# One output write of an attention moved into the next attention, and two causal mask additions moved to other places on VectorE

### What is the reference?

```python
def hybrid_mixer(h, w_in, q_norm_g, w_q_up, kv_norm_g, w_uk, w_uv, w_o, pos, slopes, n_keep):
    proj = h @ w_in
    qa, kva, kr, dq, dk, dv, iq, ik, iw = jnp.split(proj, SPLIT_POINTS, axis=-1)
    out_a = mla_group(qa, kva, kr, q_norm_g, w_q_up, kv_norm_g, w_uk, w_uv, pos)
    out_b = dsa_group(dq, dk, dv, iq, ik, iw, slopes, n_keep)
    return jnp.concatenate([out_a, out_b], axis=-1) @ w_o
...
    # in dsa_group: the index score of every query and key, and its 64 largest entries
    rel = jax.nn.relu(jnp.einsum('bthd,bsd->bths', iqb, ik) * (IDX_DIM ** -0.5))
    score = jnp.einsum('bths,bth->bts', rel, iwb).astype(jnp.float32)
    score = jnp.where(key_idx[None, None, :] <= tq[None, :, None], score, -jnp.inf)
    _, sel = lax.top_k(score, n_keep)
...
    # after each mixer: residual, layer norm, a mixture of 16 experts, layer norm
    x = layer_norm(ALPHA * x + mix, ln1_g[l], ln1_b[l])
    ffn = grouped_moe(x, router_w, router_bias, w_gate[l], w_up[l], w_down[l])
```

### What was edited?

Three things. The write of the first attention's second half (`save(1)`) is no longer made between `selection` and the sparse attention; it comes after that attention's second unit on VectorE. All that uses the written heads comes one unit later: `turn_heads(0)` and `(1)` on TensorE at unit 2 instead of 1, `heads_high` on ScalarE at 2 and 3 instead of 1 and 2, `heads_low` on VectorE at 3 and 4 instead of 2 and 3. The two causal mask additions on the index score, made together behind the four copies into `k_t`, are made apart: the first half's inside the summing loop, the second half's behind the first attention's second `take`.

```diff
@@ ScalarE: heads_beside @@
-                    if i in (1, 2):
-                        heads_high(i - 1)
+                    if i in (2, 3):
+                        heads_high(i - 2)
@@ VectorE: attention @@
-            def attention(scale, col, sparse=False, before=None, after=None, at_end=None):
+            def attention(scale, col, sparse=False, before=None, after=None, at_end=None, save_later=False):
...
                 if at_end:
                     at_end()
+                units[0] += 2 * HEADS
+                if save_later:
+                    return save
                 save(1)
-                units[0] += 2 * HEADS
@@ VectorE: the mixer @@
                 w.next("idx_masked")
+
+                def causal(half):
+
+                    dst = score[:, half, 0:P * (half + 1)]
+                    tt(dst, dst, mask[:, half, 0:P * (half + 1)], ALU.add).then_inc(S["idx_masked"], 1)
+
                 for i in range(N_IDX):
                     idx_add(i)
+                    if i == IDX_HEADS:
+                        causal(0)
...
-                for half in range(HALVES):
-                    keys = P * (half + 1)
-                    dst = score[:, half, 0:keys]
-                    tt(dst, dst, mask[:, half, 0:keys], ALU.add).then_inc(S["idx_masked"], 1)
-                w.next("idx_masked", HALVES)
...
                 def largest(i):
                     half = i // HEADS
+                    if i % HEADS == 0:
+                        w.next("idx_masked")
...
                     nc.vector.match_replace(dst, best, dst, TAKEN).then_inc(S["vector_step"], 1)
+                    if i == 1:
+                        causal(1)
...
-                attention(SC_MLA, 0, before=largest, after=take, at_end=selection)
+                save_earlier = attention(SC_MLA, 0, before=largest, after=take, at_end=selection, save_later=True)
...
                 def heads_beside(i):
 
-                    if i in (2, 3):
-                        heads_low(i - 2)
+                    if i == 1:
+                        save_earlier(1)
+                    if i in (3, 4):
+                        heads_low(i - 3)
                     if i == 14:
                         heads_low(2)
@@ TensorE: out_beside @@
-                    if i == 1:
+                    if i == 2:
                         w.next("heads_saved", 2)
                         turn_heads(0)
                         turn_heads(1)
```

### Where does the old version spend its time?

How to read it: one execution, slowest core, us unless ns; L and a number is a source line. 1 busy time by engine, 2 the same in 40 slices (tenths; PEclk the granted TensorE clock), 3 DMA queues, 4 the chain that set the end, 5 groups by cost and what they waited for, 6 DMA issues and landing times.

```text
span 1117.1 us, 16194 instructions
## 1 busy us (share of the span) xinstructions
PE 1065.3 (95%) x6210; PEld 734.3 (66%) x6210; DVE 563.0 (50%) x1079; ACT 436.5 (39%) x799; POOL 94.3 (8%) x113
## 2 busy tenths in 40 slices
PE   7999998999999999899999999989989999999996
PEld 5898987999999798686444444349877734444332
DVE  5664277676666557757322222264785642222224
ACT  5445465554554445744221111144575521211111
POOL 1200000000000021520000000031252000000000
PEclk9999999999999999899999999989989999999998
DMA  7843245555555355338999999944542989999993
GB/s 276 268 147 124 100 151 167 186 175 188 191 185 188 108 173 205 135 116 348 421 420 421 420 421 421 421 173 162 189 151 80 400 356 421 421 420 420 420 421 141
DMA packets 80781, 294.60 MB, mean 264 GB/s; under 512 B 6376, under 2 KB 39494, under 8 KB 56010
## 3 DMA queue, kind: packets, MB, share of 16 engines
q1 hardware_dynamic: 77840, 289.33, 67.8%
q10 hardware_dynamic: 2874, 4.36, 1.0%
HBM read 292.62 MB, written 1.05 MB: 263 GB/s over the span
## 4 chain that ended last, share of the span: by engine, by line
PE 82%; DVE 6%; DMA 6%; ACT 3%; issue 2%; SPq 0%; DVEq 0%; POOL 0%; ACTq 0%
PE bank L2526 16%; PE bank L2535 9%; PE bank L2060 8%; PE bank L2062 7%; PE bank L2061 7%; DMA early_w<-in_w_up 5%; PE bank L2121 4%; PE bank L2122 4%; PE bank L2123 4%; PE bank L1985 3%; PE bank L2513 3%; PE bank L2155 3%; PE bank L2558 2%; PE bank L2139 2%; PE bank L2237 1%
## 5 line engine op out<-in xcount | busy, mean ns | idle before, releaser
L1216 DVE TENSOR_TENSOR lo<-raw,hi 128x2048 fp32r<-128x2048 f32 (+4 forms) x77 | 164.6, 2145 | 59.2 <-ACT hi L753 58.8
L753 ACT CAST hi<-raw 128x2048 fp32r<-128x2048 f32 (+4 forms) x78 | 139.6, 1796 | 56.7 <-PE bank L2062 54.4
L1464 DVE TENSOR_TENSOR proj<-bank,proj 64x512 f32<-64x512 f32 x32 | 34.7, 1083 | 210.6 <-PE bank L2548 210.5
L2121 PE MATMUL bank<-xs,hi 128*128 128x256 f32 x448 | 128.4, 287 | 3.6 <-DVE xs L1248 1.5
L2060 PE MATMUL bank<-hi,xs 128*128 128x512 f32 (+2 forms) x312 | 122.3, 392 | 8.0 <-DVE xs L1252 4.6
L2122 PE MATMUL bank<-xs,hi 128*128 128x256 f32 x448 | 127.4, 284 | 0.0
L2123 PE MATMUL bank<-xs,lo 128*128 128x256 f32 x448 | 127.4, 284 | 0.0
L2062 PE MATMUL bank<-lo,xs 128*128 128x512 f32 (+2 forms) x312 | 115.5, 370 | 0.0
L2061 PE MATMUL bank<-hi,xs 128*128 128x512 f32 (+2 forms) x312 | 115.4, 370 | 0.0
L1145 ACT ACTIVATE proj<-bank 64x512 f32<-64x512 f32 x32 | 18.8, 589 | 191.6 <-PE bank L2527 191.6
L2121 PEld LDWEIGHTS bank<-xs,hi 128*128 128x128 f32 x448 | 86.7, 193 | 5.0 <-issue 3.5
(11 more groups left out here) (291 smaller groups left out, 2206.2 us busy)
## 6 DMA issues: line engine op xcount, KB each, us to landing
raw<-in_w_up SPq DMA_DIRECT2D x34, 1024.0 KB, 5.1
moe_w<-in_w_down SPq DMA_DIRECT2D x32, 1024.0 KB, 19.3
raw<-in_w_in SPq DMA_DIRECT2D x24, 1024.0 KB, 5.3
moe_w<-in_w_up SPq DMA_DIRECT2D x20, 1024.0 KB, 20.8
raw<-in_w_down SPq DMA_DIRECT2D x19, 1024.0 KB, 5.3
early_w<-in_w_gate SPq DMA_DIRECT2D x12, 1024.0 KB, 18.6
early_w<-in_w_up SPq DMA_DIRECT2D x12, 1024.0 KB, 20.7
raw<-in_w_gate SPq DMA_DIRECT2D x10, 1024.0 KB, 16.2
```

The source lines that it names most:

```text
L753: nc.scalar.copy(high(n)[:, 0:size], raw[:, n % RING, 0:size]).then_inc(S["hi_done"], 1)
L1216: tt(low(n)[:, 0:size], raw[:, n % RING, 0:size], high(n)[:, 0:size].bitcast(F32), ALU.subtract).then_inc(S["lo_done"], 1)
L2121: mm(dst, wh[:, k, col], x_hi, start=k == 0, stop=False)
```

### What were the times without the change?

| | before |
|---|---|
| time, median of 3 (lowest to highest) | 1118.51 us (1117.56 to 1120.47) |
| the profiled execution's own time | 1118.91 us |
| its span in the profile | 1117.1 us |
| mean granted TensorE clock | 0.977 |
| TensorE matmul busy | 1065.3 us (95%) |
| VectorE busy | 563.0 us (50%) |
| ScalarE busy | 436.5 us (39%) |
| first attention, first and second of the two layers | about 442 to 465 us, 812 to 834 us |
| sparse attention, both layers | about 465 to 493 us, 834 to 862 us |

### What was expected?

The prediction took a ring of short dependent steps, VectorE to ScalarE to TensorE and back, as the bound, not TensorE's rate. 2 layers x (0.6 - 0.15), about 0.9 us off 1118.5, gave 1117.6 us, range 1114.6 to 1119.8.

### What happened to the run time?

Run time stayed within half a per cent, down by 0.42%.

| | before | after |
|---|---|---|
| time, median of 8 runs each | 1118.32 us | 1113.57 us |
| lowest to highest | 1115.71 to 1120.47 us | 1110.43 to 1116.05 us |
| ratio, 95% interval | 1 | 0.9958 (0.9939 to 0.9976) |
| profiled execution, its span | 1117.1 us | 1111.9 us |
| mean granted clock in it | 0.977 | 0.980 |

The changed kernel is faster by 0.42%, 4.7 us. The prediction had 1117.6 us, with 1114.6 as its low end.

A forecast was written before the change was run, and what follows sets the result against it.

The forecast's parts named there:

- The ring: VectorE to ScalarE to TensorE at the change of attentions: followed through unit 4, 0.6 us left per layer.
- the 0.9 us that had been forecast: Whole kernel: 2 layers x (0.6 - 0.15), about 0.9 us off 1118.5.
- a loss by the masks: First attention: moving mask additions gains nothing; the larger, behind the second take, may delay unit 2 by 0.1 to 0.2 us.
- a way to lose: Behind the change of attentions: longer 0.50 clock drop, or onto w_o in both layers, loses some 2 us each, 1122 us.
- 1115 us if it goes: Behind the change of attentions: if the clock drop to 0.50 goes away, about 1115 us.
- the likeliest case: Whole kernel: 1117.6 us; within 0.3% given 0.71, faster by over 0.3% 0.18, slower 0.11.
- a first sparse unit 1.1 us sooner: VectorE at the change of attentions: with the write behind unit 1, its first sparse unit starts at about 465.6, not 466.69.
- 0.6 us left when the w_o product begins: Per layer, of the 1.1 us: the write (0.69 us and its reciprocal) and heads_low pieces still come before the w_o product.
- the later use of the heads: Sparse units: heads_low pieces, 0.69 us each, move one unit later, bringing unit 3 forward but not the last of them.
- The experts' stage: Experts' stage, where transfers are dense: could swallow even the gain of about 0.9 us.

### Why was the prediction wrong?

**The outcome and its cause.** The change took 1118.32 to 1113.57 us (ratio 0.9958, 0.9939 to 0.9976), where 1117.6 had been forecast. The cause is the write of the first attention's second half placed behind the sparse attention's second unit, together with the use of the written heads one unit later. With these two alone, and the masks left where they were, the kernel took 1114.0 us (ratio 0.9949, 0.9937 to 0.9962). They save in two ways, of about the same size. The ring of short dependent steps at the change of attentions (VectorE to ScalarE to TensorE and back) is shorter by 0.9 to 1.1 us per layer. And TensorE's granted clock mostly stays at 2.4 GHz there instead of falling to 1.2 GHz around the start of the w_o product, worth 1.1 us per layer in the traces of before and after. Beside the 0.9 us that had been forecast, 2.2 us of clock, 0.8 us more of the ring and 0.3 us of a loss by the masks that did not come make 4.2 us of the 4.7 measured.

**The step that failed: the sum had no term for the clock.** The fall to 0.50 behind the change of attentions had been seen in the row of before, and was used only as a way to lose, or as a bare "1115 us if it goes". It was neither priced into the likeliest case nor asked what it follows. Ahead of it TensorE has gaps of 0.42 and 1.09 us. Seven matmuls of zeros per layer put into those gaps of the kernel before, with nothing else changed, removed the fall in both layers of the traced execution and took the kernel to 1115.88 us (ratio 0.9975, 0.9965 to 0.9986): 2.7 us, over half of the measured gain, without any change of order. In the changed kernel the same kind of filling gained nothing (ratio 0.9959, against 0.9958 without), so it had little of the lower clock left to lose. In the traces of the four kernels without the whole move and without filling (before, the masks alone, the heads alone, the write alone) all 8 passages, one per layer, have the fall, and take 26.6 to 28.0 us from the selection to the last sparse unit. In the two with the whole move, unfilled (the change, and the same with the masks left where they were), 1 of 4 passages has it, and the four take 24.6 to 25.4 us.

What stays open is why the move spares the fall. That TensorE is less idle is in line with the filling, but the difference is small: in the 4 us that begin 4 us behind the start of the selection it is busy 2.60 us instead of 2.43, where the filling makes it 3.51, and the longest gap there is 0.94 us instead of 1.09. With one traced execution per kernel, how often the changed kernel still falls is known only roughly. The Trainium skill, "TensorE: Matmul & The Clock Gate", Part 1, says that the array's clock is gated between two levels by how busy TensorE has been lately, and that where a transition falls differs from run to run. The traces here agree: only 0.50 and 1.00 are granted (and mixtures of them where a window straddles a change), the fall went when TensorE was given more to do in the gaps, and the clock does not fall at the same point of the same kernel each time: with the masks moved alone it falls 10.5 us behind the start of the selection in the first layer and 7.9 us behind it in the second, for 3.4 and 6.8 us.

**The ring: right mechanism, undersized.** Forecast was a first sparse unit 1.1 us sooner, and 0.6 us left when the w_o product begins, since the write and the low parts of the heads have to be made later. Measured against the selection's start, with the clock whole in both: the first unit 0.90 us sooner (3.82 to 2.92 us), the w_o product 0.91 us sooner in the first layer (10.08 to 9.17 us) and 1.13 in the second (10.08 to 8.95). So nothing was given back at that point. The error is in unit 4, the fifth of the sparse units: the estimate followed the ring through it and had 0.6 us there, but it came 0.91 us sooner (8.80 to 7.89 us behind the selection), and it is unit 4 that lets the w_o product begin: ScalarE takes this unit's exponential ahead of the copy that TensorE waits for just before the product. In two layers that is 2.0 us instead of 1.2.

**Why both halves are needed.** The forecast had taken the later use of the heads only as something that shifts work. It is what makes the move of the write possible to use: with the write moved and the heads used where they had been, TensorE stood 2.06 us in front of the turning, because its program has the turning ahead of the scores of unit 2, and the time was that of before (ratio 1.0000, 0.9986 to 1.0013), although the first unit came 0.9 us sooner. With the heads used later and the write unmoved it was 1120.09 us (ratio 1.0016, 1.0000 to 1.0031).

**The masks: no gain shown, as forecast, but no cost either.** Forecast was no gain and a loss of 0.1 to 0.2 us per layer. Moved apart alone they gave 1118.79 us (ratio 1.0004, 0.9991 to 1.0017), an interval too wide to tell a loss of 0.3 us. The traces show none there: unit 2 of the first attention stood 1.82 us behind unit 0 with and without them. The unit reuses the buffer that ScalarE's first exponential reads, and that comes behind ScalarE's table load of 1.28 us. With the mask in its new place that exponential's last step ends at 444.40 us, after the mask (444.00 to 444.41) has run beside it, and the unit begins at 444.54.

**The experts' stage swallowed nothing.** From the last sparse unit to the first gather of the experts it is 31.0 us in the traces of before and after alike, and what the first layer had gained (2.04 us at that gather) was still there at the second layer's index sums (2.30 us).

**What is chance, and what stays open.** The first attention is 0.68 and 0.75 us shorter in the profiled execution of after. Over all eight traces it has two lengths, 19.8 to 19.9 us and 20.5 to 20.6. Its own stretch at the lower clock, which every trace has, lasts 6.8 us in the short ones and 10.2 us in the long ones; it begins 2.4 to 3.9 us behind the first scores in the short and 2.0 to 2.3 us behind them in the long; a kernel with the masks unmoved shows 19.91 us in one layer and 20.55 in the other. So most of that is the moment at which the clock falls, not the change. Yet all 6 passages with the masks apart are short, against 4 of 10 with them together. By the timing of the masks alone a gain of up to 1.0 us (0.09%) isn't excluded. Open is also how the gain splits by times alone: the two filled kernels differ by 1.35 us in their medians, with intervals that overlap, where the traces say 2.0.

### What carries over to other kernels?

At a hand-over between two chains of small dependent steps, issue the new chain's first steps ahead of the old one's last write, and move the consumers of that write by as much in every engine's program: here, with one of the two alone, an engine just waited at another instruction of its program, and the gain was nil. When a row of the trace shows TensorE's granted clock at 0.50 just behind a stretch of gaps, put a price on it, from the same stage at both clocks, and ask whether the change shortens those gaps; a few matmuls of zeros in the gaps were a cheap test here that measured this share by itself. And before a difference between two traces is put down to an edit, compare the same stage in the second layer and in another kernel's trace.

### What did the runs show of the hardware that was not expected?

- Gaps as short as 1.09 us, between matmuls that go on all the time, stood ahead of the fall to 0.50 in both layers of the kernel before; with them filled there was no fall in the traced execution. The length of a gap isn't shown to be what counts: a gap of 0.94 us stayed in the changed kernel, which fell in neither layer of its trace.
- The price comes later than the gaps: the longest lies at 469.2 to 470.3 us, the clock is still 1.00 there (below), and the half rate, from 471.8 us on, falls mostly on the dense w_o product that starts at 473.13 us. The stretch of 3.4 us cost 1.1 us by the traces, 0.2 ahead of the product's start and 0.9 behind it.

```profile
468.00:470.00 2.00, 0.82 (x3) 0.43 (x3) 1.97 (x6) 1.40 (x6) 1.05 (x1) 1.00 0.00 0
```

- Where a stretch of 3.4 us lay earlier, over units that wait anyway, it cost 0.7 us instead of 1.1 or 1.5; one of 6.8 us over the w_o product cost 2.2.
- Matmuls of zeros into an unused bank, 0.26 us each in a row, cost no measurable time in these gaps: in the changed kernel, whose traced execution had no lower clock there to lose, the filled stage is as long as the unfilled one, to 0.02 us.
